# Modulation vectors made on token partitions, a last gate loaded behind the gathers, and unread matmuls on TensorE

## The chip, the cores and the metric

One Trainium2 chip, all 8 of its cores, one launch. Each core computes the output of 64 of the 512 tokens and needs nothing from the others, so there is no exchange between cores. The metric is the device time of the slowest core in microseconds. Everything is float32.

## The reference

One layer over x (512 x 1024) with a context prefix (256 x 1024). Cut to what matters here:

```python
sh1, sc1, gt1, sh2, sc2, gt2 = split(silu(c) @ w_mod + b_mod, 6)      # w_mod: 1024 x 6144
hx = rms_norm(x, g_pre1) * (1 + sc1) + sh1
zx = hx @ w_in                                                     # u, v, q, kv, gates ga and gb
o_a = chunk_sgu(u, v, ...)            # spatial gating
o_b = attend(q, k, v)                 # latent attention over 768 keys
y = (sigmoid(ga) * (o_a @ w_pa) + sigmoid(gb) * (o_b @ w_pb)) @ w_o
x = x + gt1 * rms_norm(y, g_post1)
hx2 = rms_norm(x, g_pre2) * (1 + sc2) + sh2
# peer: 8 heads; per token and head the 16 best of 16384 experts by product keys
q = hx2 @ w_pq;  s1 = q[:128] @ k1.T;  s2 = q[128:] @ k2.T;  top 16 of the sums
act = gelu(u_exp[idx] . hx2);  p = sum(softmax(top) * act * v_exp[idx])
x = x + gt2 * rms_norm(p, g_post2)
```

The context tokens use a modulation of their own (from c_ctx), but only sh1 and sc1 of it.

## The kernel before

**Weights.** All weights are streamed from HBM by SyncE's queue, in pieces of mostly 1 MiB (128 partitions x 2048 floats), in the fixed order `LOADS`. They land in 12 slots of `raw` and, before `pq0`, in two or three slots of the ring `uv` too. `places()` gives each piece its slot; a load into a used slot waits until TensorE has used the piece before it (`piece_used`, counted in the order `USED`).

**TensorE's order is written out by hand.** A chunk of 1024 output columns goes through `wide`: four quarters of two k tiles, each k tile a matmul for the left 512 columns into rows 0 to 63 of a PSUM bank and one for the right 512 into rows 64 to 127 ("a pair": 64 tokens on either half). A chunk of 512 columns goes through `half` twice. The six modulation vectors are twelve 512 chunks `mod0` to `mod11`, with `silu_c` (32 columns, two of them real) as the stationary operand: four k tiles side by side in the array. Their result is stacked by k group; ScalarE copies it (`stack`, L730), TensorE adds the groups and brings features onto partitions (`turn`, L441), and VectorE adds the bias into `modT` (`take_mod`, L934). Three vectors of the second half (a2 = (1 + sc2) * g_pre2, gt1 * g_post1, sh2), and later gt2 * g_post2, are then brought back to token partitions, where every one of 64 tokens sees the same row: VectorE makes eight diagonal tiles (`set_vec`, L1066), and TensorE multiplies them by ones (`spread`, L432), and ScalarE copies the result.

**Stages.** Key latents, attention (up to about 118 us), then `mod8`, `gb`, `mod9`, `pa`, `mod4`, `mod5`, `pb`, `mod6`, `mod7` and the turn of m. Then `o` (L405), the norm of y (square on ScalarE L858, sum over the two halves on TensorE L663, root on ScalarE), x1, the norm of x1, h2 (L1108), its turn (L424), `pq0` (L385), its turn, `scored(0)` (L675), and on VectorE the top-16 search `choose(0)`, which ends in the expert numbers `idx` (L1156). `mod10` and `mod11` stand on TensorE in the shadow of that search.

**Gathers.** 64 slots (4 head pairs x 16). GpSimd gathers slot n (1 MiB: a u row and a v row per token and head) into `uv[n % 8]` as soon as TensorE has released slot n - 8 (`uv_used`). VectorE forms the dot products (L1176), ScalarE the gelu (L910), VectorE a diagonal tile of the weights (L1183), and TensorE adds weight times v row into bank 6 with one pair of matmuls (L710). `pq2`, `pq3` and the other searches are threaded between slots. The last slot's gather is cut in two, u rows and v rows. Then the norm of the result: square (L918), sum (L715), root, and the output `y_out` (L1205, L1208) by two DMAs.

PSUM: banks 0 and 1 alternate for the chunks in `PROJ` (`stack_bank`), banks 2 and 3 for the `TURNS`; a bank is written again only when `stack_read` or `turn_read` says that it was read.

Of the kernel before, what the change touches and what calls it, by code (L numbers as in the profile page):

```python
# [16 lines left out]
U32 = mybir.dt.uint32  # L17
# [43 lines left out]
GT2_AT, NAT_AT, GATE_AT = 9, 38, 44  # L61

C_BMOD, C_C, C_PRE1, C_POST1, C_PRE2, C_POST2, C_GQ, C_GKV, C_SGU, C_END = 0, 48, 64, 72, 80, 88, 96, 98, 99, 107
# [3 lines left out]
ORDER = ["mod2", "mod3", "mod0", "mod1", "latent", "v0", "uq", "uk", "v1", "u", "ga", "mod8", "gb", "mod9", "pa", "mod4", "mod5", "pb", "mod6", "mod7",  # L68
         "o", "pq0", "pq1", "mod10", "mod11", "pq2", "pq3"]

LOADS = ["mod2", "mod3", "latent", "mod0", "mod1", "uq", "uk", "v0"] + ORDER[ORDER.index("v1"):ORDER.index("gb")] + ["uv"] + ORDER[ORDER.index("gb"):]
WIDE = ("u", "ga", "gb", "pa", "pb", "o")
parts = lambda c: 1 if c in ("uk", "uv") else 4 if c in WIDE else 2
pieces = lambda chunks: [(c, h) for c in chunks for h in range(parts(c))]
USED = pieces(ORDER)
USED.insert(USED.index(("gb", 2)), ("uv", 0))
PIECE_AT = {p: i for i, p in enumerate(USED)}

PROJ = [c for c in ORDER if c not in ("latent", "uq", "uk")]
# [3 lines left out]
SPREADS = ["a2", "gt1", "sh2", "gt2"]  # L83

def places():

    held, count, slot_of, load_of, before = {}, {}, {}, {}, {}  # L90
    for n, (c, h) in enumerate(pieces(LOADS)):
        free = [*range(N_RAW)]
        if n < pieces(LOADS).index(("pq0", 0)):
            free += [N_RAW + 5, N_RAW + 6]
            if n >= pieces(LOADS).index(("u", 2)):
# [24 lines left out]
def layer(nc, inp, out):  # L120
    with ExitStack() as top:
# [49 lines left out]
        diag_vec = over("diag_vec", "small", 0, [P, KD, P])  # L171
        h2n = over("h2n", "small", 4 * K4, [P, D])
        x1_nat = over("x1_nat", "small", 8 * K4, [P, CH])
        sh2_nat = over("sh2_nat", "small", 10 * K4, [P, CH])
        x_nat = over("x_nat", "small", 12 * K4, [P, CH])
        a2_nat = over("a2_nat", "small", 15 * K4, [P, CH])
        gt1_nat = over("gt1_nat", "small", 17 * K4, [P, CH])
# [7 lines left out]

        gt2_nat = over("gt2_nat", "raw", 2 * K4, [P, CH])
        y_out = over("y_out", "raw", 4 * K4, [P, CH])
        y_sq = over("y_sq", "raw", 6 * K4, [P, CH])
# [14 lines left out]
        silu_c = sb("silu_c", [P, KD, COLS])  # L203
        modT = sb("modT", [P, 48, 2])
        a1 = sb("a1", [P, KD, 2])
        a2 = sb("a2", [P, KD])
        gt1 = sb("gt1", [P, KD])
        gt2 = sb("gt2", [P, KD])
# [13 lines left out]
        h2T = over("h2T", "sga", 0, [P, KD, OWN])  # L222
        mT = over("mT", "uT", 0, [P, KD, OWN])
# [18 lines left out]
        expert_last = sb("expert_last", [P, 1])  # L242
        idx = sb("idx", [P, SLOTS], U32)
        idx_last = sb("idx_last", [P, 2], U32)
# [58 lines left out]
        def _(sp):  # L303
            sp.dma_start(vecs[:, :], inp["vecs"]).then_inc(sem("vecs_in"), 16)
            for c, h in pieces(LOADS):
                i = PIECE_AT[c, h]
                if BEFORE[i] is not None:
# [5 lines left out]
                src = inp[c][h]  # L313
# [4 lines left out]
                if c == "uk":  # L318
                    for name, table in (("rope_k", rope_k[:, :, :, :].rearrange("p a b c -> p (a b c)")), ("rope_q", rope_q[:, :, :].rearrange("p a b -> p (a b)")),
                                        ("wsT", wsT[:, :, :].rearrange("p a b -> p (a b)")), ("kT", kT[:, :, :].rearrange("p a b -> p (a b)")), ("iota", iota[:, :])):  # L320
                        sp.dma_start(table, inp[name]).then_inc(sem("small_in"), 16)

# [5 lines left out]
        def _(pool):  # L328
            nc.gpsimd.memset(silu_c[:, :, :], 0.0).then_inc(sem("zeros_set"), 1)
# [23 lines left out]
            for n in range(SLOTS):  # L353
# [7 lines left out]
                if n < SLOTS - 1:  # L361
                    nc.gpsimd.indirect_dma_start(out=uv[:, n % N_UV, :], out_offset=None, in_=inp["experts"],  # L362
                                                 in_offset=bass.IndirectOffsetOnAxis(ap=idx[:, n:n + 1], axis=0)).then_inc(uv_in[n % N_UV], 16)
            pool.wait_ge(sem("idx_last_set"), 2)

            for i, arrived in enumerate((uv_in[n % N_UV], sem("last_v_in"))):
                nc.gpsimd.indirect_dma_start(out=uv[:, n % N_UV, i * D:(i + 1) * D], out_offset=None, in_=inp["experts"].rearrange("e (i d) -> (e i) d", i=2),
                                             in_offset=bass.IndirectOffsetOnAxis(ap=idx_last[:, i:i + 1], axis=0)).then_inc(arrived, 16)

        @block.tensor  # L370
        def _(pe):
# [23 lines left out]
            def wide(c, quarters, tokens):  # L395

                b = PROJ.index(c) % 2
                for q in quarters:
                    if q == 0:
                        stack_free(c)  # L400
                    piece_loaded(pe, c, q)
                    w = loaded(c, q).rearrange("p (k n) -> p k n", k=2)
                    for k in range(2 * q, 2 * q + 2):
                        for h in range(2):
                            last = nc.tensor.matmul(half_rows(h, b), tokens[:, k, 0:OWN], w[:, k % 2, h * CH:(h + 1) * CH], start=k == 0, stop=k == KD - 1)  # L405
                    last.then_inc(piece_used, 1)

# [18 lines left out]

            def spread(c):

                pe.wait_ge(sem("vec_set"), SPREADS.index(c) + 1)
                turn_free(c)  # L430
                for h in range(2):
# [855 lines left out]
```

## Time and profile before

| | |
|---|---|
| median of 3 runs | 429.41 us (428.94 to 453.13) |
| profiled execution | 429.57 us |
| its span, slowest core | 427.4 us (cores 423.2 to 427.4) |
| TensorE busy, weight loads busy | 74%, 29% |
| VectorE, ScalarE, GpSimd busy | 43%, 19%, 21% |
| read from HBM | 138.31 MB, 324 GB/s over the span |
| mean granted TensorE clock of the slowest core | 0.780 |

### The profile page before, as it was taken

Reading aid. Unit: us, or ns where it says so; the run is one execution under the profiler, and the core shown is the slowest. Engines: PE = TensorE matmul, PEld = TensorE weight load, DVE = VectorE, ACT = ScalarE, POOL = GpSimd, SP = SyncE. Lnnn points to the kernel's source line nnn. Section 1 sums busy time; section 2 is a strip of 40 time slices with the busy share of each in tenths; the row PEclk is TensorE's granted clock in tenths of the full one; section 3 lists DMA queues with packets and bytes.
Section 4 is the critical chain, followed back from the end, with each engine's and each line's share of the span. In section 5 each row is a group of like instructions: output and inputs, shape, how many; then the busy total and the mean of one; then the engine's idle time right before and its main releaser. Section 6 shows DMA issues by size and latency. Waiting matters only on the chain.

```text
span 427.4 us, 3664 instructions; the slowest of 8 cores (423.2 to 427.4 us)
## 1 busy us (share of the span) xinstructions
PE 318.2 (74%) x1294; PEld 122.0 (29%) x1294; DVE 185.1 (43%) x449; ACT 83.2 (19%) x191; POOL 88.7 (21%) x79
## 2 busy tenths in 40 slices
PE   1769999999997999858915756688555666666663
PEld 0259657634344433313411211113000111010110
DVE  0077524213320102130818858945686454444453
ACT  1034114251422210121410300311003001000002
POOL 1040000000000000000062423434443443443400
PEclk9999999999999999697955966585655565555566
DMA  8999999999999999999999999999999999999991
GB/s 205 326 342 347 309 353 338 332 333 349 344 317 351 340 344 329 340 345 350 314 321 324 343 330 346 343 344 334 337 305 331 340 341 343 343 340 344 340 307 29
DMA packets 20420, 138.81 MB, mean 325 GB/s; under 512 B 2545, under 2 KB 2993, under 8 KB 4274
## 3 DMA queue, kind: packets, MB, share of 16 engines
q1 hardware_dynamic: 10816, 71.27, 49.9%
q0 software_dynamic: 9360, 67.11, 46.4%
q10 hardware_dynamic: 226, 0.20, 0.2%
q8 instruction: 10, 0.16, 0.1%
q14 instruction: 8, 0.07, 0.1%
HBM read 138.31 MB, written 0.26 MB: 324 GB/s over the span
## 4 chain that ended last, share of the span: by engine, by line
PE 45%; DMA 40%; DVE 6%; issue 4%; ACT 2%; POOL 1%; SPq 0%; DVEq 0%; ACTq 0%; POOLq 0%
DMA uv<-in_experts,idx 37%; PE PS L385 11%; PE PS L405 10%; PE PS L462 4%; PE PS L710 4%; DMA raw<-in_mod 3%; PE PS L441 3%; PE PS L577 2%; PE PS L576 2%; POOL uv L362 1%; PE PS L616 1%; DVE wkv L293 1%; PE PS L432 1%; PE PS L506 1%; DVE uv L1176 1%
## 5 line engine op out<-in xcount | busy, mean ns | idle before, releaser
L710 PE MATMUL PS<-uv,diag 128*64 128x512 f32 x256 | 112.9, 982 | 76.2 <-DVE diag L1183 76.2
L362 POOL DMA_INDIRECT uv<-in_experts,idx x63 | 80.0, 1269 | 290.2 <-DVE idx L1156 184.2
L1176 DVE SCALAR_TENSOR_TENSOR uv<-uv,h2n 128x1024 f32<-128x1024 f32 x64 | 78.4, 1225 | 82.3 <-DMA uv<-in_experts,idx 81.8
L710 PEld LDWEIGHTS PS<-uv,diag 128*64 128x64 f32 x256 | 18.0, 189 | 162.3 <-DVE diag L1183 147.8
L910 ACT ACTIVATE dots<-dots 128x1 f32<-128x1 f32 x64 | 13.0, 203 | 176.3 <-DVE uv L1176 176.3
L385 PE MATMUL PS<-raw,silu_c 128*32 128x512 f32 x184 | 26.5, 680 | 11.5 <-DMA raw<-in_mod 11.5
L934 DVE TENSOR_TENSOR modT<-PS,vecs 128x8 f32<-128x8 f32 x12 | 2.0, 166 | 64.5 <-PE PS L441 64.5
L462 PE MATMUL PS<-wkv,xT_all 128*128 128x192 f32 x96 | 19.3, 364 | 3.2 <-DVE wkv L293 3.2
L385 PE MATMUL PS<-raw,h2T 128*64 128x512 f32 x64 | 20.2, 785 | 0.8 <-ACTq L744 0.8
L1183 DVE TENSOR_SCALAR diag<-stacked_i,dots,gate_w 128x64 f32<-128x64 f32 x64 | 19.9, 311 | 1.1 <-ACT dots L910 1.1
L462 PEld LDWEIGHTS PS<-wkv,xT_all 128*128 128x128 f32 x96 | 18.1, 216 | 6.5 <-DMA xT_all<-in_xT_all 4.8
L730 ACT COPY stk<-PS 128x512 f32<-128x512 f32 x16 | 9.4, 585 | 50.0 <-PE PS L385 50.0
L405 PE MATMUL PS<-raw,hT 128*64 128x512 f32 x80 | 18.4, 597 | 0.0
L441 PEld LDWEIGHTS PS<-pick,stk 128*128 128x128 f32 x96 | 13.9, 222 | 13.1 <-ACT stk L730 7.3
L441 PE MATMUL PS<-pick,stk 128*128 128x2 f32 x96 | 14.8, 276 | 2.1 <-ACT stk L730 2.1
L1026 DVE TENSOR_REDUCE top_s<-PS 128x1 f32<-128x768 f32 x4 | 3.8, 957 | 17.8 <-PE PS L577 17.8
L957 DVE TENSOR_REDUCE ssum<-sq 128x128 f32<-128x1024 f32 x6 | 11.3, 1931 | 0.4 <-ACT sq L761 0.4
L385 PEld LDWEIGHTS PS<-raw,silu_c 128*32 128x32 f32 x184 | 4.6, 114 | 23.1 <-issue 19.7
L385 PE MATMUL PS<-raw,hT 128*128 128x512 f32 x24 | 11.1, 605 | 0.0
L385 PEld LDWEIGHTS PS<-raw,h2T 128*64 128x64 f32 x64 | 5.9, 185 | 14.8 <-issue 13.5
L405 PE MATMUL PS<-raw,mT 128*64 128x512 f32 x32 | 9.1, 732 | 0.0
L405 PEld LDWEIGHTS PS<-raw,hT 128*64 128x64 f32 x80 | 5.4, 136 | 9.9 <-issue 9.8
(227 smaller groups left out, 312.0 us busy)
## 6 DMA issues: line engine op xcount, KB each, us to landing
raw<-in_mod SPq DMA_DIRECT2D x23, 1024.0 KB, 23.5
raw<-in_pq SPq DMA_DIRECT2D x8, 1024.0 KB, 31.9
raw<-in_ga SPq DMA_DIRECT2D x4, 1024.0 KB, 24.3
raw<-in_o SPq DMA_DIRECT2D x4, 1024.0 KB, 26.6
xT_all<-in_xT_all SPq DMA_DIRECT2D x3, 1024.0 KB, 24.9
raw<-in_v SPq DMA_DIRECT2D x3, 1024.0 KB, 18.7
raw<-in_u SPq DMA_DIRECT2D x3, 1024.0 KB, 18.8
raw<-in_gb SPq DMA_DIRECT2D x3, 1024.0 KB, 28.9
```

What stands on the lines that cost most here:

```text
L362: nc.gpsimd.indirect_dma_start(out=uv[:, n % N_UV, :], out_offset=None, in_=inp["experts"], in_offset=bass.IndirectOffsetOnAxis(ap=idx[:, ...
L385: last = nc.tensor.matmul(stack_bank(c)[rows, :], columns[:, k, 0:width], w[:, k - h * HALF, :], start=k < groups, stop=k >= KD - groups)
L405: last = nc.tensor.matmul(half_rows(h, b), tokens[:, k, 0:OWN], w[:, k % 2, h * CH:(h + 1) * CH], start=k == 0, stop=k == KD - 1)
L441: last = nc.tensor.matmul(turn_bank(c)[:, n * width:(n + 1) * width], stacked(c)[:, n * P:(n + 1) * P], adds, start=True, stop=True)
L462: last = nc.tensor.matmul(kv_bank(t // 2)[:, t % 2, :], xT_all[:, t // 2, k, t % 2 * P:(t % 2 + 1) * P], wkv[:, int(t >= NXT), k, :], star ...
L576: nc.tensor.matmul(PS[:, b + n, 0:k1 - k0], q, ckvT[:, k0:k1], start=True, stop=False)
L710: last = nc.tensor.matmul(half_rows(h, 6), diag[:, n % 8, :], uv[:, n % N_UV, D + h * CH:D + (h + 1) * CH], start=n == 0, stop=n == SLOTS - 1)
L730: nc.scalar.copy(stacked(c), stack_bank(c)).then_inc(stack_read[PROJ.index(c) % 2], 1)
L910: nc.scalar.activation(dots[:, n:n + 1], dots[:, n:n + 1], ACT.Gelu_apprx_tanh).then_inc(sem("acts_set"), 1)
L957: nc.vector.tensor_reduce(ssum[:, t * P:(t + 1) * P], sq[t % 2][:, :, :].rearrange("p k t -> p t k"), AX.X, ALU.add).then_inc(sem("ssum_se ...
L1176: nc.vector.scalar_tensor_tensor(out=u, in0=u, scalar=1.0, in1=h2n[:, :], op0=ALU.mult, op1=ALU.mult, accum_out=dots[:, n:n + 1]).then_inc ...
L1183: nc.vector.tensor_scalar(diag[:, n % 8, :], stacked_i[:, :], dots[:, n:n + 1], gate_w[:, n:n + 1], ALU.mult, ALU.mult).then_inc(sem("diag ...
```

## The change

Each part in words, then the core of the diff.

- **Vectors on token partitions.** sc2, gt1, sh2 and gt2 become wide chunks of 1024 columns, with `silu_w` (silu(c) repeated over 64 columns) as the stationary operand, so that their result stands on token partitions at once. The bias comes first into the bank, by two matmuls that spread a row of `rows_in` (14 rows: four biases and three gains, `spread_rows`). The gains g_pre2, g_post1, g_post2 are spread in the same way and copied by ScalarE; VectorE then multiplies from the bank. Stacks, turns, `take_mod` and diagonal tiles of `mod4` to `mod11` go away. Only `mod0` to `mod3` stay.
- **`o` inside the shift.** Two quarters of `sh2` stand ahead of `o`, two behind it, between the norm sums.
- **Last gate behind the gathers.** gt2 has five pieces (three of 1 MiB, two of half of that). The first is loaded ahead of `pq2` and used at slot 38; the other four are loaded when gather 62 has landed, and their 12 matmuls stand behind the last norm sum. `y_out` is then (gate from the bank) * z + x1. The last gather is no longer cut in two.
- **Unread matmuls.** `busy(n)` issues n pairs of matmuls into bank 7, which nobody reads: one ahead of mT, two behind each quarter of `o`, several between and behind the norm sums, and in the last ten slots three pairs behind each slot's product (one behind the last).
- The curve of `ga` on ScalarE moves ahead of the wait for `pv_full`.

```diff
-TURNS = ["mod2", "mod3", "mod0", "mod1", "u", "mod8", "mod9", "x", "mod4", "a2", "mod5", "mod6", "gt1", "mod7", "m", "sh2", "h2", "pq0", "pq1", "mod10", "mod11",
-         "pq2", "pq3", "gt2"]
+ORDER = ["mod2", "mod3", "mod0", "mod1", "latent", "v0", "uq", "uk", "v1", "u", "ga", "sc2", "gb", "pa", "gt1", "pb", "sh2", "o", "pq0", "pq1", "pq2", "pq3", "gt2"]
+late = [("gt2", h) for h in range(1, 5)]
+USED = pieces(*ORDER[:ORDER.index("sh2")]) + pieces("sh2")[0:2] + pieces("o") + pieces("sh2")[2:4] + pieces("pq0", "pq1", "pq2", "pq3", "gt2")
+TURNS = ["mod2", "mod3", "mod0", "mod1", "g_pre2", "u", "g_post1", "x", "g_post2", "m", "h2", "pq0", "pq1", "pq2", "pq3"]
...
+                if (c, h) == late[0]:
+                    sp.wait_ge(uv_in[(SLOTS - 2) % N_UV], 16 * ((SLOTS - 2) // N_UV + 1))
...
+            def busy(pairs):
+                for i in range(2 * pairs):
+                    nc.tensor.matmul(half_rows(i % 2, 7), ones[:, 0:OWN], xT_own[:, :, :].rearrange("p k t -> p (k t)"), start=True, stop=True)
...
+            def spread_rows(c, b, stop):
+                for h in range(2):
+                    last = nc.tensor.matmul(half_rows(h, b), ident[0:ROWS, ROW_OF[c] + h:ROW_OF[c] + h + 1].to_broadcast([ROWS, OWN]), rows_in[:, :], start=True, stop=stop)
+                return last
...
+            spread("g_pre2")
...
-            half("mod8", 0, silu_c, COLS)
+            wide("sc2", (0, 1), silu_w)
             turn_nat("u", u_nat, "u_set")
-            half("mod8", 1, silu_c, COLS)
+            wide("sc2", (2, 3), silu_w)
...
             wide("gb", (0, 1), hT)
-            turn("mod8")
+            spread("g_post1")
...
-            mod("mod9")
...
-            turn("mod9")
...
             wide("pa", (2, 3), uT)
-            mod("mod4")
-            half("mod5", 0, silu_c, COLS)
-            turn("mod4")
-            spread("a2")
-            half("mod5", 1, silu_c, COLS)
+            wide("gt1", (0, 1), silu_w)
+            spread("g_post2")
+            wide("gt1", (2, 3), silu_w)
             pe.wait_ge(sem("ob_set"), 1)
-            wide("pb", (0, 1), obT)
-            turn("mod5")
-            wide("pb", (2, 3), obT)
-            mod("mod6")
-            half("mod7", 0, silu_c, COLS)
-            turn("mod6")
-            spread("gt1")
-            half("mod7", 1, silu_c, COLS)
-            turn("mod7")
+            wide("pb", range(4), obT)
+            wide("sh2", (0,), silu_w)
             turn_nat("m", gb_nat, "m_set")
-            spread("sh2")
+            wide("sh2", (1,), silu_w)
+            busy(1)
             pe.wait_ge(sem("mT_set"), 1)
-            wide("o", range(4), mT)
+            for q in range(4):
+                wide("o", (q,), mT)
+                busy(2)
...
             norm_sums(0)
+            wide("sh2", (2,), silu_w)
+            busy(1)
             norm_sums(1)
+            busy(1)
+            wide("sh2", (3,), silu_w)
+            busy(2)
...
             turn_nat("h2", h2_nat, "h2_set")
+            busy(1)
             pe.wait_ge(sem("h2T_set"), 1)
             proj("pq0", h2T)
+            busy(1)
             turn("pq0")
...
-            mod("mod10")
             scored(1)
-            mod("mod11", between="mod10")
-            turn("mod11")
...
-                if n == NAT_AT:
-                    spread("gt2")
+                if n == GATE_AT:
+                    wide("gt2", (0,), silu_w)
...
                 last.then_inc(sem("uv_used"), 1)
+                if n >= HOT_FROM:
+                    busy(3 if n < SLOTS - 1 else 1)
...
             last.then_inc(sem("y_ssq"), 1)
+            wide("gt2", range(1, 5), silu_w)
...
+            proj_done(dve, "sh2")
+            chain(nc.vector.scalar_tensor_tensor(out=h2_nat[:, :], in0=spare[:, :], scalar=st(S_NR + 1), in1=stack_bank("sh2"), op0=ALU.mult, op1=ALU.add))
...
+            chain(nc.vector.scalar_tensor_tensor(out=z[:, :], in0=bank(6), scalar=st(S_YR), in1=g2_nat[:, :], op0=ALU.mult, op1=ALU.mult))
+            proj_done(dve, "gt2")
+            chain(nc.vector.tensor_tensor(z[:, :], stack_bank("gt2"), z[:, :], ALU.mult))
+            nc.vector.tensor_tensor(y_out[:, :], z[:, :], x1_nat[:, :], ALU.add).then_inc(sem("out_done"), 1)
```

## Rows read from the trace of the kernel before

**Rows 1.** The page, 40 equal slices of the span (10.69 us each)
```profile
PEclk9999999999999999697955966585655565555566
DMA  8999999999999999999999999999999999999991
GB/s 205 326 342 347 309 353 338 332 333 349 344 317 351 340 344 329 340 345 350 314 321 324 343 330 346 343 344 334 337 305 331 340 341 343 343 340 344 340 307 29
```

**Rows 2.** DMA view: queues (packets, MB, share), issues with us to landing
```profile
q1 hardware_dynamic: 10816, 71.27, 49.9%
q0 software_dynamic: 9360, 67.11, 46.4%
...
uv<-in_experts,idx POOLq DMA_INDIRECT x63, 17.7
...
vecs<-in_vecs SPq DMA_DIRECT2D x1, 53.5 KB, 2.6
```

**Rows 3.** Windows: busy us of each engine, clock, DMA share, GB/s
```profile
180.00:182.00 2.00, 2.00 (x10) 0.65 (x8) 0.00 (x0) 0.00 (x0) 0.00 (x0) 0.76 0.96 340
205.00:213.00 8.00, 7.32 (x54) 3.40 (x50) 7.45 (x30) 4.15 (x7) 0.00 (x0) 1.00 1.00 309
213.00:216.00 3.00, 2.29 (x17) 1.37 (x16) 0.55 (x4) 2.15 (x3) 2.09 (x3) 0.85 0.97 311
416.00:417.00 1.00, 0.38 (x2) 0.00 (x0) 0.84 (x1) 0.00 (x0) 0.00 (x0) 1.00 0.25 102
```

**Rows 4.** Chain that ended last: start us, us, what
```profile
113.89 3.58 PE PS L405 x16
...
134.33 0.98 PE PS L441 x8
...
140.73 1.85 PE PS L385 x16
...
155.80 1.01 PE PS L432 x4
...
175.04 1.97 PE PS L432 x4
177.01 8.91 PE PS L405 x32
```

**Rows 5.** Order of time, 184 to 216 us; in brackets idle before
```profile
186.69 0.28 PE L663 MATMUL PS<-stat,stacked_i 128*64 128x1 f32 x4 [0.79 <-ACT squares_out L858]
...
189.28 0.28 PE L663 MATMUL PS<-stat,stacked_i 128*64 128x1 f32 x4 [2.31 <-ACT squares_out L862]
...
190.98 0.97 PE L424 MATMUL PS<-ident,h_nat 128*128 128x128 f32 x4 [1.42 <-DVE h_nat L1108]
...
192.74 6.25 PE L385 MATMUL PS<-raw,h2T 128*64 128x512 f32 x16 [0.79 <-ACTq L744]
...
194.50 0.24 PEld L385 LDWEIGHTS PS<-raw,h2T 128*64 128x64 f32 x2 [0.62 <-issue]
195.35 0.24 PEld L385 LDWEIGHTS PS<-raw,h2T 128*64 128x64 f32 x2 [0.62 <-issue]
...
203.33 0.37 ACT L882 COPY s_cur<-PS 128x256 f32<-128x256 f32 x1 [2.14 <-PE PS L675]
...
212.91 0.17 DVE L1156 SCALAR_TENSOR_TENSOR idx<-chosen 128x16 uint32<-128x16 f32 x1
```

**Rows 6.** SyncE's queue in order of time: start us, us of issuing
```profile
180.47 7.71 SPq L314 DMA_DIRECT2D raw<-in_pq  x4
```

**Rows 7.** Order of time, 395 to 428 us
```profile
396.07 1.97 PE L710 MATMUL PS<-uv,diag 128*64 128x512 f32 x4 [1.45 <-DVE diag L1183]
...
419.76 1.90 PE L710 MATMUL PS<-uv,diag 128*64 128x512 f32 x4 [0.65 <-DVE diag L1183]
...
421.70 0.60 ACT L918 ACTIVATE y_sq<-PS 128x512 f32<-128x512 f32 x1 [0.83 <-PE PS L710]
...
424.20 0.52 SPq L324 DMA_DIRECT2D out<-y_out  x1
```

More of the change, by code:

```diff
@@ L72 @@
[L72 to L75, printed above, removed]
+GATE_AT = 38
+HOT_FROM = SLOTS - 10
+C_BMOD, C_C, C_PRE1, C_GQ, C_GKV, C_SGU, C_END = 0, 16, 32, 40, 42, 43, 51
+ROW_OF = {"sc2": 0, "gt1": 2, "sh2": 4, "gt2": 6, "g_pre2": 8, "g_post1": 10, "g_post2": 12}
+ROWS = 14
+ORDER = ["mod2", "mod3", "mod0", "mod1", "latent", "v0", "uq", "uk", "v1", "u", "ga", "sc2", "gb", "pa", "gt1", "pb", "sh2", "o", "pq0", "pq1", "pq2", "pq3", "gt2"]
@@ L76 @@
+WIDE = ("u", "ga", "gb", "pa", "pb", "o", "sc2", "gt1", "sh2")
+parts = lambda c: 1 if c in ("uk", "uv") else 4 if c in WIDE else 5 if c == "gt2" else 2
+pieces = lambda *chunks: [(c, h) for c in chunks for h in range(parts(c))]
+late = [("gt2", h) for h in range(1, 5)]
+USED = pieces(*ORDER[:ORDER.index("sh2")]) + pieces("sh2")[0:2] + pieces("o") + pieces("sh2")[2:4] + pieces("pq0", "pq1", "pq2", "pq3", "gt2")
 USED.insert(USED.index(("gb", 2)), ("uv", 0))
 PIECE_AT = {p: i for i, p in enumerate(USED)}
+LOADS = pieces("mod2", "mod3", "latent", "mod0", "mod1", "uq", "uk", "v0") + [p for p in USED[PIECE_AT["v1", 0]:] if p not in late and p != ("gt2", 0)]
@@ L222, in layer @@
         h2T = over("h2T", "sga", 0, [P, KD, OWN])
+        y_out = over("y_out", "sgb", 0, [P, CH])
+        y_sq = over("y_sq", "sga", 0, [P, CH])
         mT = over("mT", "uT", 0, [P, KD, OWN])
@@ L360, in _ @@
                     pool.wait_ge(sem("uv_used"), n - N_UV + 1)
[L361 to L368, printed above, removed]
+                nc.gpsimd.indirect_dma_start(out=uv[:, n % N_UV, :], out_offset=None, in_=inp["experts"],
+                                             in_offset=bass.IndirectOffsetOnAxis(ap=idx[:, n:n + 1], axis=0)).then_inc(uv_in[n % N_UV], 16)
         @block.tensor
@@ L400, in wide @@
                         stack_free(c)
+                        if c in ROW_OF:
+                            spread_rows(c, b, stop=False)
                     piece_loaded(pe, c, q)
                     w = loaded(c, q).rearrange("p (k n) -> p k n", k=2)
-                    for k in range(2 * q, 2 * q + 2):
+                    ks = range(2 * q, 2 * q + 2) if c != "gt2" or q < 3 else [q + 3]
+                    for k in ks:
                         for h in range(2):
-                            last = nc.tensor.matmul(half_rows(h, b), tokens[:, k, 0:OWN], w[:, k % 2, h * CH:(h + 1) * CH], start=k == 0, stop=k == KD - 1)
+                            last = nc.tensor.matmul(half_rows(h, b), tokens[:, k, 0:OWN], w[:, k - ks[0], h * CH:(h + 1) * CH], start=k == 0 and c not in ROW_OF, stop=k == KD - 1)
                     last.then_inc(piece_used, 1)
+            def busy(pairs):
+                for i in range(2 * pairs):
+                    nc.tensor.matmul(half_rows(i % 2, 7), ones[:, 0:OWN], xT_own[:, :, :].rearrange("p k t -> p (k t)"), start=True, stop=True)
             def mod(c, between=None):
@@ L1156, in choose @@
                     nc.vector.scalar_tensor_tensor(out=idx[:, mine], in0=chosen[:, 0, :], scalar=float(NK), in1=chosen[:, 1, :], op0=ALU.mult, op1=ALU.add).then_inc(sem("idx_set"), 1)
-                    if j == PAIRS - 1:
-                        last = slice(TOP - 1, TOP)
-                        chain(nc.vector.scalar_tensor_tensor(out=expert_last[:, :], in0=chosen[:, 0, last], scalar=float(NK), in1=chosen[:, 1, last], op0=ALU.mult, op1=ALU.add))
-                        for i in range(2):
-                            nc.vector.tensor_scalar(idx_last[:, i:i + 1], expert_last[:, :], 2.0, float(i), ALU.mult, ALU.add).then_inc(sem("idx_last_set"), 1)
                     dve.wait_ge(sem("soft_out"), j + 1)
```

121 lines of the change are left out of this document (39 added, 82 removed).

## The prediction

> **What bounds the kernel now.** I read the page's slices first. The DMA digits stand at 9 from the second slice to the last but one, while the granted clock falls to about half of full speed in the second half [rows 1]. So the transfers never rest. Two queues carry them: 71.3 MB of weights and tables on SyncE's queue, 67.1 MB of gathered experts on GpSimd's [rows 2]. The gathers wait for the expert numbers, so it is weights first, then gathers. In the windows they are still at full share, with 309 and 311 GB/s, where the one gives way to the other, from 205 to 216 us [rows 3]; in the middle of the gathers the slices say some 340.
>
> The chain of waits tells a second story. From 15 us to 213 us it runs almost wholly through TensorE, with no DMA wait in it [rows 4]. Both are true: the weights drain at about 215.6 us (the first 20 slices of 10.69 us add up to 70.6 MB at 213.7 [rows 1], some 0.7 MB short of the weights and tables), and the first expert numbers are written at 212.91 [rows 5]. The two limits meet within 3 us of each other. So two things set the moment the gathers can end: the bytes ahead of them, and the moment the expert numbers exist. Whichever is later counts. From the numbers to the end of DMA work (416.2 us, where the share drops to 0.25 [rows 3]) it is 416.2 - 213.1 = 203.1 us, and after that comes a tail of 11.2 us. The profiled execution took 429.57 us, 2.2 us more than its span of 427.4, and the median of the three shown is 429.41, the same within noise.
>
> **Bytes.** Nothing is loaded less; 3 MiB of the last gate (3.15 MB) go from before the gathers to behind gather 62. At 340 GB/s that is 9.2 us off the byte limit: weights would drain at about 206 us. That is the possible gain. It is worth something only if the expert numbers come 9 us earlier too. I checked the ring: the last weights but the late ones need slots freed by the first and third piece of `o`, at about 177 and 185 us. SyncE's queue now issues the last `pq` pieces from 180.47 on [rows 6] with some 25 us of transfers ahead of them, so 18 us or more remain and the DMA does not starve. The pieces of `o` land at about 165 to 175 us by their place in the byte order, before TensorE asks for them. So no matmul before the gathers waits for data, and every one that is added in TensorE's order counts unless it sits in a wait for another engine.
>
> **TensorE up to `o`.** Two matmuls side by side on both row halves (a pair) take 3.58 / 4 = 0.895 us at full clock [rows 4]. From 118.3 to the start of `o` at 177.0 are 58.7 us. Removed: six `mod` chunks at 1.85 = 11.1, six turns at 0.98 = 5.9, three spreads 1.01 + 1.01 + 1.97 = 4.0, and the waits that they and the late `ga` curve cause, gaps in the same chain, 2.7 + 0.7 + 1.4 = 4.8; together 25.8. Added: `sc2`, `gt1` and half of `sh2` at 20 pairs = 17.9, three row spreads and three spreads of gains at 0.9 = 5.4, one unread pair 0.9; together 24.2. The added adds on VectorE are two of about 0.7 us beside TensorE. The small vector work that goes was beside TensorE as well. `o` starts at 177.0 - 1.6 = 175.4.
>
> **`o` and the norms.** `o` took 8.91 us [rows 4], since the clock was at half until 181 (0.76 over 180 to 182) [rows 3]. Now its last matmul has 8 pairs of its own and 6 unread ones before it: 14 x 0.895 = 12.5 us, so it ends at 187.9, against 185.95 (+2.0). Behind it TensorE still has two unread pairs (1.8 us), where the squares needed only 0.75 (the first norm sum stands at 186.69 [rows 5]), and the first norm sum follows at 189.8, +3.1. The second sum came 2.6 us after the first, at 189.28; now a quarter of `sh2` and an unread pair, 2.7 to 3.0 us, stand ahead of it: +3.4. Then one pair, another quarter of `sh2` and two pairs (4.5 us) stand ahead of the turn of h2, which came 1.7 us after the second sum at 190.98 [rows 5]: it starts at about 197.6 (+6.6). `pq0` gives back 6.25 - 3.6 = 2.7 us by running at full clock; its unread pair costs 0.3 beyond the stack copy. The rest up to the expert numbers is unchanged: s_cur at 207.4 instead of 203.33, the numbers at 217.0 instead of 212.91 [rows 5]. With a pair at 0.86 instead of 0.895 it would be 1 us less. So the numbers come **4 us later** (3 to 5), and the 9 us of bytes are spent in an idle DMA from 206 to 219. The gathers end at 416.2 + 4 = 420.
>
> **The gathers.** Nothing in them gets shorter. The `gt2` piece at slot 38 adds three pairs against the one of the old spread; it delays one release by 4 us, with five or six gathers queued (17.7 us from issue to landing [rows 2] at 3.1 us each), so nothing. On POOL nothing else is moved; only the zeros at its start go, and they lay beside the first load. ScalarE's second curve for the wide columns lies there too, and the 14 rows of gains on SyncE's queue are 28 KB among the tables. The split of the last gather goes, same bytes.
>
> **The last ten slots.** This is the largest term. Before, the weights of slot 54 reach TensorE at 396.07, 20.1 us before the DMA ends, and the last product starts at 419.76 [rows 7]. TensorE now has in slots 54 to 62 four pairs each and one in 63: 37 pairs. At the start it is at half clock; one matmul of `pq0` there took 0.855 us (194.50 to 195.35 [rows 5]), 1.71 a pair. Taking as much cold work as `pq0` did, three pairs in 5.3 us, 34 pairs remain at 0.86 to 0.895: 29.2 to 30.4 us. It ends at 396.07 + 35.1 = 431.2 on the old scale, 15.0 us after the DMA end, where it ended at 421.7, 5.5 after. Four pairs a slot are 3.5 us, a gather is 3.1: the filler does not fit, and the arrears are never worked off. Queued behind it are the last products, and for them waits ScalarE's square. Cost **9.5 us** (8 to 11).
>
> The Trainium skill, "TensorE: Matmul & The Clock Gate", section "Wait — 56ns, not 53.3ns?", has 215.7 ns for a warm matmul of 512 columns. Four of the profile's records to a pair would make 0.863 us a pair, an estimate; by it the last ten slots end 0.5 us sooner than my middle value. By its section "What's actually happening" a TensorE kept busy is granted 2.4 GHz, one left idle 1.2; the clock in this trace agrees (half after the pauses round 174, full from 181 [rows 3]). Taken alone, for slots that all fit, that rule would make the last product and the gate's 12 matmuls some 6 us shorter than at half clock, as 7 pairs at 1.71 against 0.895 give; my sum takes them at full clock already.
>
> **The tail.** The old one: last product ends 421.66, square 421.70, `y_out` to the queue at 424.20, end 427.4 [rows 7]. New: square and sum 0.8 + 0.3, then the 12 matmuls of `gt2` behind them, 6 pairs = 5.3 us, two VectorE steps 0.7 + 0.7 with gaps 0.15, and the same 3.2 us to the end. The late pieces: issued after gather 62, 3.15 MB at 340 GB/s = 9.3 us and 2 to 3 us before it, as a small load alone needed 2.6 [rows 2]; all in at about 9.5 us after the DMA end of the gathers (8 to 12), so they are hidden behind the unread matmuls' arrears. End of DMA + 15.0 + 1.1 + 5.3 + 1.55 + 3.2 = + 26.2, against + 11.2.
>
> Sum: 427.4 + 4 + 15.0 = 446.4 of span, with 2.2 around it 448.6. I forecast **448.5 us, 4.4% slower**. Its own bounds are 442 to 454.
>
> **Rivals.**
> 1. The fillers are free: TensorE would have stood waiting for data at the same places. Were the pieces of `o` late by 4 us or more against my byte count, the unread pairs in it would only fill. Against it: no piece is waited for in the chain. The numbers then come by 206, the gathers end at the byte limit 416.2 - 9.2 = 407, the tail is set by the late gate (9.5 + 0.9 + 1.55 + 3.2 + 1 = 16): 423 + 2.2 = 425, within 2% on the fast side. This is the other side; it decides as soon as a wait on a load shows ahead of each `o` quarter. Chance 0.13.
> 2. Only the last ten slots fit (a slot's arrival slower than 3.5 us, or shorter unread matmuls), the start of the gathers slips as said: 420 + 16 + 2.2 = 438. At the 2% border (I take 2% as what a measurement can tell from no change). Chance 0.10.
> 3. The reverse: the start is early (byte limit), but the last ten slots pay: 407 + 26.2 + 2.2 = 435.5. Chance 0.07.
> 4. The clock does not rise in the last slots: 37 pairs x 1.71 = 63 us instead of 35: 477. Against it: it rose by 181 in `o` [rows 3] after some 6 us without a pause. Chance 0.02.
>
> **How the numbers follow.** My case has 0.68. Range 433 to 455: it takes in my case's bounds, rivals 2 and 3 and leaves out 1 and 4. Faster by over 2%: 0.04, a part of rival 1 with a faster gather rate; within 2%: 0.20, the rest of it and parts of 2 and 3; slower 0.76.
>
> **What would show it.** Right: `o` spread over some 14 us at full clock; a hole in the DMA slices around 210 us; expert numbers near 217; in the last ten slots TensorE busy without a pause, each product behind four pairs, the last one 15 us after the last gather landed; then 5 us of `gt2` matmuls with their pieces long landed. Wrong: waits on loads in front of `o`'s quarters; unread pairs well under 0.86 us; the last product within 6 us of the last gather.

## The result, and the profile after

| | before | changed |
|---|---|---|
| median | 429.41 us | 446.23 us |
| ratio, 95% interval | | 1.0388 (1.0358 to 1.0417) |
| span of the slowest core | 427.4 us | 443.1 us |
| spans of all cores | 423.2 to 427.4 | 440.1 to 443.1 |
| mean granted clock, slowest core | 0.780 | 0.818 |

Slower by 3.9%, with TensorE at a *higher* clock. Executions in which one die ran longer at a lower granted clock than the other are left out of every ratio and every median, here and below. The forecast was 448.5 us, in a range of 433 to 455.

The page's slices of the changed kernel, 11.08 us each, beside [rows 1]:

```profile
PEclk9999999999989999999657565756555575658999
DMA  8999999999999999994199999999999999999980
GB/s 232 337 336 344 331 344 342 335 336 347 342 343 333 341 331 347 339 339 159 38 305 339 342 345 342 346 338 339 314 326 347 341 345 335 342 339 337 302 290 24
```

The DMA had no idle slice between its first and its last before. Now slices 19 and 20 carry 159 and 38 GB/s: the weights have drained and no expert number exists. The first gathered bytes move at 220 us, 3.3 us behind the numbers, where before the last weights still ran while the gathers began. The clock is near full (nines and one 8) up to slice 19, and again from slice 38. The windows of [rows 3] (busy us of PE, PEld, DVE, ACT, POOL; clock; DMA share; GB/s) show the same hole, 309 GB/s turned into 17 in the second line; the first line is the stretch of the norms, in which the clock before stood at 0.79 on this core:

```profile
186.00:202.00 16.00, 16.00 (x84) 5.50 (x82) 3.21 (x6) 2.52 (x7) 0.00 (x0) 1.00 1.00 347
205.00:213.00 8.00, 6.85 (x37) 2.90 (x34) 5.23 (x26) 2.41 (x5) 0.00 (x0) 1.00 0.04 17
```

**`o` and the norms.** The chain of the changed kernel through `o` (L408 are its quarters, L414 the unread pairs; start, us). Four quarters and four fillers alternate, 1.72 us each, and none waits. [rows 4] had one piece of 8.91 us; now it is 12.0 us from the first quarter to the end of the last:

```profile
176.78 1.72 PE PS L408 x8
178.49 1.72 PE PS L414 x8
...
188.79 1.71 PE PS L414 x8
```

The same stretch in order of time, lines that answer to [rows 5]. The square of y starts at 188.84. The first norm sum (L668) follows at 190.34, the turn of h2 at 197.54 (190.98 before). `pq0` needs 3.61 us instead of 6.25, but the expert numbers stand at 216.66 instead of 212.91:

```profile
188.84 0.60 ACT L862 ACTIVATE squares_out<-PS 128x512 f32<-128x512 f32 x1 [14.17 <-PE PS L408]
...
190.34 0.23 PE L668 MATMUL PS<-stat,stacked_i 128*64 128x1 f32 x4
...
197.54 0.66 PE L432 MATMUL PS<-ident,h_nat 128*128 128x128 f32 x4
...
199.04 3.61 PE L385 MATMUL PS<-raw,h2T 128*64 128x512 f32 x16
...
216.66 0.17 DVE L1143 SCALAR_TENSOR_TENSOR idx<-chosen 128x16 uint32<-128x16 f32 x1
```

**The last ten slots.** The chain from slot 54 on (L717 is a slot's real product, L414 three unread pairs). Through eight slots the pattern repeats with a period of 3.43 us, and no slot waits for its diagonal tile or its gather. This is what arrears look like in a chain: the DMA has vanished from it, and only one engine is left, with most of its time in work that nobody reads:

```profile
398.53 1.97 PE PS L717 x4
400.50 3.22 PE PS L414 x12
403.73 0.86 PE PS L717 x4
404.58 2.58 PE PS L414 x12
...
431.19 0.86 PE PS L717 x4
432.05 0.86 PE PS L414 x4
...
433.13 5.23 PE PS L408 x24
```

**The tail**, in order of time, beside [rows 7]. The late pieces of the gate are asked for at 419.34, when gather 62 is in; the last dot product starts at 422.60. It is done before 424, but ScalarE's square waits till 432.10 for the product. The gate's 12 matmuls run behind it at full clock, 433.13 to 438.4; their pieces were all in by about 431 (DMA share 0.01 from 431 to 432), and the output goes out at 439.89:

```profile
419.34 3.45 SPq L320 DMA_DIRECT2D raw<-in_gt  x4
...
422.60 1.23 DVE L1156 SCALAR_TENSOR_TENSOR uv<-uv,h2n 128x1024 f32<-128x1024 f32 x1 [1.43 <-DMA uv<-in_experts,idx]
...
432.10 0.60 ACT L917 ACTIVATE y_sq<-PS 128x512 f32<-128x512 f32 x1 [6.52 <-PE PS L717]
...
438.45 0.69 DVE L1183 TENSOR_TENSOR z<-PS,z 128x512 f32<-128x512 f32 x1 [4.03 <-PE PS L408]
...
439.89 0.52 SPq L331 DMA_DIRECT2D out<-y_out  x1
```

Two intervals measure the tail on every core without regard to when its gathers ended: from the start of the last dot product to the start of the square ("arrears"), and from there to the issue of the output ("gate"). All cores of each profile, with the median of the eight:

| kernel | last dot to square | square to output |
|---|---|---|
| before | 3.6 to 3.9 us, median 3.8 | 2.5 us |
| changed | 9.5 to 11.0, median 10.1 | 7.8 |

### The profile page after: what moved, and what is told of

Same layout as the page of the kernel before. It is cut to its first block, busy times and chain, and to the rows that moved or that the text cites. A ratio compares the mean times of both kernels' runs of the same rounds, so it can differ in the third digit from the quotient of the medians.

```text
span 443.1 us, 3846 instructions; the slowest of 8 cores (440.1 to 443.1 us)
## 1 busy us (share of the span) xinstructions
PE 352.2 (79%) x1414; PEld 132.1 (30%) x1414; DVE 180.4 (41%) x434; ACT 79.0 (18%) x183; POOL 85.7 (19%) x77
## 4 chain that ended last, share of the span: by engine, by line
PE 57%; DMA 32%; DVE 5%; issue 4%; POOL 2%; SPq 0%; ACT 0%; DVEq 0%
DMA uv<-in_experts,idx 29%; PE PS L408 17%; PE PS L414 9%; PE PS L385 6%; PE PS L717 6%; PE PS L473 4%; DMA raw<-in_mod 3%; PE PS L452 2%; PE PS L438 2%; POOL uv L367 2%; PE PS L588 2%; PE PS L587 1%; PE PS L629 1%; DVE wkv L296 1%; PE PS L517 1%
## 5 line engine op out<-in xcount | busy, mean ns | idle before, releaser
L717 PE MATMUL PS<-uv,diag 128*64 128x512 f32 x256 | 105.2, 921 | 69.8 <-DVE diag L1163 69.6
L717 PEld LDWEIGHTS PS<-uv,diag 128*64 128x64 f32 x256 | 18.3, 182 | 145.7 <-DVE diag L1163 120.5
L414 PE MATMUL PS<-xT_own,ones 128*64 128x512 f32 x172 | 41.0, 601 | 0.0
L408 PE MATMUL PS<-raw,silu_all 128*64 128x512 f32 x112 | 29.4, 666 | 0.0
L385 PE MATMUL PS<-raw,silu_all 128*32 128x512 f32 x64 | 11.8, 830 | 11.1 <-DMA raw<-in_mod 11.1
L408 PE MATMUL PS<-raw,hT 128*64 128x512 f32 x88 | 20.2, 598 | 0.0
L414 PEld LDWEIGHTS PS<-xT_own,ones 128*64 128x64 f32 x172 | 12.3, 140 | 24.9 <-issue 24.9
L385 PE MATMUL PS<-raw,h2T 128*64 128x512 f32 x64 | 18.0, 710 | 0.0
L408 PEld LDWEIGHTS PS<-raw,silu_all 128*64 128x64 f32 x112 | 8.0, 149 | 18.4 <-issue 18.4
L956 DVE TENSOR_REDUCE ssum<-sq 128x128 f32<-128x1024 f32 x6 | 11.2, 1925 | 0.0
L385 PE MATMUL PS<-raw,hT 128*128 128x512 f32 x24 | 11.1, 605 | 0.0
L933 DVE TENSOR_TENSOR modT<-PS,vecs 128x8 f32<-128x8 f32 x4 | 0.7, 168 | 25.0 <-PE PS L452 25.0
L740 ACT COPY stk<-PS 128x512 f32<-128x512 f32 x8 | 4.7, 586 | 28.6 <-PE PS L385 28.5
L408 PEld LDWEIGHTS PS<-raw,hT 128*64 128x64 f32 x88 | 5.9, 136 | 11.2 <-issue 11.1
```

Of the source, the lines that this page charges most:

```text
L385: last = nc.tensor.matmul(stack_bank(c)[rows, :], columns[:, k, 0:width], w[:, k - h * HALF, :], start=k < groups, stop=k >= KD - groups)
L414: nc.tensor.matmul(half_rows(i % 2, 7), ones[:, 0:OWN], xT_own[:, :, :].rearrange("p k t -> p (k t)"), start=True, stop=True)
L717: last = nc.tensor.matmul(half_rows(h, 6), diag[:, n % 8, :], uv[:, n % N_UV, D + h * CH:D + (h + 1) * CH], start=n == 0, stop=n == SLOTS - 1)
L956: nc.vector.tensor_reduce(ssum[:, t * P:(t + 1) * P], sq[t % 2][:, :, :].rearrange("p k t -> p t k"), AX.X, ALU.add).then_inc(sem("ssum_se ...
```

## The experiments

The kernels ran on three chips, the first four on the first of them. Each chip ran the kernel before as well. On the first chip that took 429 to 431 us in four executions and 434 to 435 in six, so ratios are rough there and the profiles say more. On the second chip it took 436.0 us (12 runs), so those four kernels are compared with each other and by ratio only. On the third it took 429.2.

### The fillers of the last ten slots, alone in the kernel before

`busy` is defined as in the changed kernel.

```diff
...
                 last.then_inc(sem("uv_used"), 1)
+                if n >= SLOTS - 10:
+                    busy(3 if n < SLOTS - 1 else 1)
```

> The kernel before, with the unread matmuls of the last ten slots alone. The theory (four pairs a slot don't fit between two gathers): 37 pairs from slot 54 on take 33 to 34 us where the old ten products took 25.6, so the last product ends 8 us later, and the whole takes 437.5 us (436 to 439). The rival (the pairs only fill waits, and a warm TensorE shortens the last product): 428.5 us.

Measured: ratio 1.015 (1.007 to 1.023), so 3 to 10 us; 2% lies inside the interval, and by time alone the case is unclear. The profiled execution took 439.4 us, the lowest 437.4 against the lowest 429.1 of the kernel before. TensorE (start, us) and the last lines of the tail:

```profile
397.73 1.98 PE L714 MATMUL PS<-uv,diag 128*64 128x512 f32 x4 [1.06 <-DVE diag L1189]
399.49 3.71 PE L410 MATMUL PS<-xT_own,ones 128*64 128x512 f32 x12
...
430.50 1.02 PE L714 MATMUL PS<-uv,diag 128*64 128x512 f32 x4
```

```profile
420.04 1.22 DVE L1182 SCALAR_TENSOR_TENSOR uv<-uv,h2n 128x1024 f32<-128x1024 f32 x1
...
431.57 0.60 ACT L924 ACTIVATE y_sq<-PS 128x512 f32<-128x512 f32 x1 [8.56 <-PE PS L714]
```

From the start of slot 54's product (397.73) to that of slot 63's (430.50) are 32.8 us; before it was 23.7 [rows 7]. From the last dot to the square are now 11.1 to 12.7 us over the cores, against 3.6 to 3.9: **8 us in this interval (medians 12.0 and 3.8), and the fillers are the only edit**. The fillers are not free, which the interval shows and the ratio alone would not; they did shorten the last product from 1.90 to 1.02 us.

### The changed kernel without them

```diff
-                if n >= HOT_FROM:
-                    busy(3 if n < SLOTS - 1 else 1)
```

> The changed kernel without the unread matmuls of the last ten slots. If the terms of the prediction simply add, 9.5 us go: 436.7 us. If the late gate is next in line (its last piece lands at 431 us of the profile, and its 12 matmuls then meet a TensorE at half clock, up to 10 us), only 2 to 3 us go: 443.5 us. Fillers that cost nothing: 446.2 us, unchanged.

Measured: 442.26 us, 4.0 less than the changed kernel's 446.23, which was not run beside it; ratio to the kernel before on this chip 1.015 (1.012 to 1.018). Tail, and the gate's matmuls on TensorE:

```profile
421.54 1.23 DVE L1154 SCALAR_TENSOR_TENSOR uv<-uv,h2n 128x1024 f32<-128x1024 f32 x1 [0.73 <-DMA uv<-in_experts,idx]
...
425.43 0.60 ACT L915 ACTIVATE y_sq<-PS 128x512 f32<-128x512 f32 x1 [0.91 <-PE PS L717]
...
436.06 0.52 SPq L331 DMA_DIRECT2D out<-y_out  x1
```

```profile
423.41 1.97 PE L717 MATMUL PS<-uv,diag 128*64 128x512 f32 x4 [1.35 <-DVE diag L1161]
...
426.40 8.09 PE L408 MATMUL PS<-raw,silu_all 128*64 128x512 f32 x24
```

The square comes 3.6 to 3.9 us behind the last dot, as before: 6 us of arrears are gone. But on this core the 12 gate matmuls now take 8.09 us instead of 5.35 (the same view of the changed kernel), at half clock till 432; on two of the other cores they wait for their pieces. Square to output grows from 7.8 us to between 9.0 and 10.8. From last dot to output the median of the cores falls from 17.9 to 13.6 us, by 4.4, which agrees with the 4.0 between the two chips. The two ratios, 1.039 and 1.015, would make it 10, since most executions of the kernel before took 434 us here. So two terms of the prediction don't add: of 9.5 us, only 4 come back, since the late gate is next in line.

### The changed kernel without the pairs in `o`

```diff
             for q in range(4):
                 wide("o", (q,), mT)
-                busy(2)
```

> The changed kernel without the two unread pairs behind each quarter of o. The theory (each pair in o is on the path): the expert numbers come 6.5 us earlier, at 210.2 instead of 216.7 us, the hole in the DMA shrinks from 16 us to 9, and the whole takes 439.7 us. The rival (a wait on something else hides them): unchanged, 446.2 us.

Measured in one execution, so there is no interval: 442.86 us. The expert numbers of the eight cores stand at 209.8 to 212.7 us, median 210.7, against 215.5 to 216.7, median 216.5: 5.7 us earlier. The pairs in `o` were on the path. The time fell by 3.4 us only, where 6.5 were expected: the spans of the eight cores have a median of 436.5 us, but the slowest took 441.0. It is the core that had the clock at 0.79 from 116 to 132 us, the latest numbers (212.7) and the longest way from last dot to square (12.3 us, median 10.0).

### Without any unread pair ahead of the gathers

```diff
-                busy(2)                # behind each quarter of o
...
-            busy(1)                    # ahead of mT, behind sh2 quarter 2, the second norm sum, the turn of h2, pq0
...
-            busy(2)                    # behind sh2 quarter 3
```

> The changed kernel without any unread pair ahead of the gathers. The theory: 6.5 us of those in o and some 2.9 us of the others, numbers at 207.3 us, just behind the 206 us at which the weights have drained; 436.8 us. If the fillers round the norms kept the clock up, pq0 runs at half clock for a while and 2 to 3 us come back: 439.5 us. The rival of the free fillers: 446.2 us.

Measured: profiled execution 440.2 us, lowest 437.8, ratio 1.0145 (1.0065 to 1.0226). Numbers at 206.8 to 211.7, median 208.3: 8.1 us earlier, where 9.4 were expected. The two latest cores are those that lost the clock twice, from 116 to 132 (0.79) and in the norms (0.89 from 186 to 202; 1.00 on the other six). On core 1, one of the six, TensorE has these real pauses, in brackets:

```profile
182.06 0.28 PE L666 MATMUL PS<-stat,stacked_i 128*64 128x1 f32 x4 [0.79 <-ACT squares_out L855]
...
184.65 0.28 PE L666 MATMUL PS<-stat,stacked_i 128*64 128x1 f32 x4 [0.54 <-ACT squares_out L859]
...
187.78 0.66 PE L432 MATMUL PS<-ident,h_nat 128*128 128x128 f32 x4 [1.08 <-DVEq L1088]
```

They are 0.5 to 1.1 us each. A pair is 0.86 us: one fits into the longest of them, two fit into none. And six of eight cores kept the full clock without any filler, where in the kernel before none did (0.61 to 0.81). The quarters of `sh2` between the sums are real work in the same place and the likely reason; no run leaves them out alone.

### Two pairs a slot instead of three

```diff
-                    busy(3 if n < SLOTS - 1 else 1)
+                    busy(2 if n < SLOTS - 1 else 1)
```

It ran twice, first on the second chip, then on the third, beside the unaltered changed kernel.

> The changed kernel with two unread pairs in each of the last ten slots instead of three. The theory: three pairs a slot are 2.6 us at full clock, under the 3.1 us of a gather, so no arrears are left at the last slot; the last product ends 6 us earlier, the clock stays up for the gate's matmuls, and the landing of the late pieces at 431 us sets the end: 440 us (439 to 441.5). If arrears are not the cause, the same 446 us.

> The changed kernel itself, unaltered, so that the other kernels of this call have it on the same chip: 1.038 of the kernel before (1.035 to 1.042).

> Two unread pairs a slot instead of three, beside the changed kernel on one chip. The profile on another chip had the last dot product 3.4 us ahead of the square, where the changed kernel has 10, but the gate's matmuls then wait for their pieces. The theory: 17.8 us from the last dot product to the output's issue become 13.2, so 4 to 5 us faster than the changed kernel beside it (ratio 1.028). If the arrears are not the cause: no difference between the two.

Measured on the third chip: changed kernel 446.59 us, 1.041 (1.038 to 1.044); two pairs 440.89, **1.029 (1.027 to 1.031)**: 5.7 us less. TensorE in its last slots:

```profile
421.72 1.03 PE L717 MATMUL PS<-uv,diag 128*64 128x512 f32 x4
422.58 1.89 PE L414 MATMUL PS<-xT_own,ones 128*64 128x512 f32 x8
424.29 1.03 PE L717 MATMUL PS<-uv,diag 128*64 128x512 f32 x4
...
426.61 1.94 PE L408 MATMUL PS<-raw,silu_all 128*64 128x512 f32 x8 [0.22 <-DMA raw<-in_gt]
...
433.21 1.08 PE L408 MATMUL PS<-raw,silu_all 128*64 128x512 f32 x4 [0.16 <-DMA raw<-in_gt]
```

A slot is 2.57 us of work, less than the 3.1 between gathers. From last dot to square are 3.2 to 4.4 us. Then the gate's matmuls, at full clock, stand waiting for their pieces ("DMA raw<-in_gt" in the brackets, on every core), here from 426.6 to 434: square to output 8.8 to 10.8. The landing of the late pieces sets the end.

On the second chip the same kernel took 452.9 us, ratio 1.041 (1.036 to 1.047). Its tail shows the same anatomy (3.0 to 3.9 us from last dot to square); but its expert numbers came at 218.5 to 226.0 us, with the granted clock below full in several slices of dense matmuls. The kernels without fillers lost less there (212.3 to 219.9). The miss of that expectation (440 us) is thus ahead of the gathers; why the clock fell on that chip was not tried.

### The gate loaded ahead of the gathers

```diff
-LOADS.insert(LOADS.index(("pq2", 0)), ("gt2", 0))
-LOADS += late                                   # and the wait for gather 62
+LOADS = ... + USED[PIECE_AT["v1", 0]:]          # gt2 behind pq3
...
-                    wide("gt2", (0,), silu_w)
+                    wide("gt2", (0, 1), silu_w)
+                if n == GATE_AT + 4:
+                    wide("gt2", (2, 3, 4), silu_w)
...
-            wide("gt2", range(1, 5), silu_w)
```

With the unread pairs, and then without any; beside them the changed kernel without any pairs.

> The changed kernel with all of gt2 loaded behind pq3 and multiplied at slots 38 and 42; the unread matmuls stay. The theory: its 3.15 MB fill the hole in the DMA from 205 to 220 us and cost nothing, the gathers end as before, and the tail loses the 12 matmuls but keeps the arrears: 446.2 - 4 = 442 us. The rival (the bytes ahead of the gathers cost 9 us): 451 us.

> The same without any unread matmul: what is left of the change are the vectors on token partitions and o inside the shift. The byte limit of 215.6 us is back and the numbers come by 208 to 212 us, so the gathers end as in the kernel before, with a tail 0.7 us longer: 430 us (428.5 to 431.5). If the vector part itself gains by earlier numbers: 425 us; if wide chunks cost more than they save: 433 us.

> The changed kernel without any unread matmul. The runs so far give 7.6 us for those ahead of the gathers and 3.8 us for those of the last ten slots (the 6.6 us by which the last product comes earlier, less 2.9 us for the gate's matmuls at half clock). If the two are independent: 446.2 - 11.4 = 434.8 us, still slower than before by some 5 us, which is then the late gate's tail against its bytes. The rival, that the fillers were the whole loss: 429.5 us or less.

| second chip | median | ratio to before (interval) | last dot to square, to output |
|---|---|---|---|
| early gate, fillers | 452.3 us | 1.040 (1.034 to 1.047) | 9.7 to 11.3, 3.8 us |
| late gate, no filler | 444.1 | 1.019 (1.013 to 1.025) | 3.9, 9.2 to 13.1 |
| early gate, no filler | 438.4 | **1.005 (1.002 to 1.009)** | 3.5 to 3.9, 3.8 to 3.9 |

The last two differ in the place of the gate alone: 3 MiB behind the gathers cost 5.7 us when nothing else is in the way, and the interval from square to output shows where (median 9.9 against 3.9). The last row is the change reduced to the vectors on token partitions and `o` inside the shift: half a per cent slower than before, which is less than the 2% counted as a difference, though its interval is clear of 1. 1.3 us of it are the two VectorE steps more behind the square (3.8 against 2.5 us). Both kernels without filler came out slower than expected: 1.019 where 434.8 us meant 1.012, and 1.005 at the upper edge of 428.5 to 431.5 us. The first row's 452.3 missed its 442 ahead of the gathers, as the two-pair kernel did on this chip (numbers at 217.5 to 225.8); its interval from square to output, 3.8 us, is the 4 us shorter that was expected.

### One spread moved

```diff
-            spread("g_pre2")           # ahead of the sv matmuls
...
             wide("sc2", (0, 1), silu_w)
+            spread("g_pre2")
             turn_nat("u", u_nat, "u_set")
```

> The changed kernel with the spread of g_pre2 (a stationary operand of 14 rows) moved from ahead of the sv matmuls to behind the first half of sc2. In the changed kernel five of eight cores fell to half clock at about 121 us though TensorE had no pause, right behind a row spread, 16 short matmuls and another row spread. If that sequence is the cause: granted clock 1.00 on all cores from 116 to 132 us, expert numbers by 215.6 us on all, total 1 us less. If it is not: five cores or so at 0.89 again, same time.

Measured, third chip: 1.037 (1.034 to 1.041) against the changed kernel's 1.041 beside it, 2.0 us by the medians (444.54 and 446.59), with overlapping intervals, so a gain in time is not shown. The clock from 116 to 132 us is 1.00 on all eight cores (seven of eight had 0.89 beside it), and the numbers came at 213.9 to 216.0, median 215.2 against 216.5. One line, of the slowest core:

```profile
116.00:132.00 16.00, 16.00 (x78) 1.00 0.98 334
```

### The version that the runs point to

```diff
-late = [("gt2", h) for h in range(1, 5)]
+late = [("gt2", h) for h in range(3, 5)]        # 1 MiB; gt2 0 to 2 used at slots 38 and 42
...
-                if n >= HOT_FROM:
-                    busy(3 if n < SLOTS - 1 else 1)
+                if HOT_FROM <= n < SLOTS - 1:
+                    busy(2)
+            wide("gt2", (3,), silu_w)
...
-            wide("gt2", range(1, 5), silu_w)
+            wide("gt2", (4,), silu_w)
```

and no pairs ahead of mT and in `o`, one each behind `sh2` quarter 3, the turn of h2 and `pq0`, and the spread of g_pre2 moved.

> What the runs point to: no unread pairs in o, one each only in three waits round the norms, two pairs a slot in the last ten, the spread of g_pre2 moved, and only 1 MiB of the gate behind the gathers (3.1 us of bytes), half of its matmuls ahead of the last norm sum. Numbers at 208 to 212 us, weights drained at 212.5, gathers end 3 us sooner than in the kernel before, a tail of 12 to 14 us instead of 11.2: ratio to the kernel before 0.998 (0.993 to 1.008). The rival, that any part of the gate behind the gathers costs more than its bytes give back by 5 us: 1.01.

Measured: 427.44 us, ratio **0.9961 (0.9942 to 0.998)**; the kernel before beside it 429.17. Its page and its tail:

```profile
DMA  7999999999999999999999999999999999999972
GB/s 198 333 339 347 321 344 344 316 338 342 345 345 338 337 349 333 339 336 350 341 331 344 337 341 328 335 347 338 344 332 331 348 321 338 332 349 341 334 267 84
```

```profile
411.56 1.04 SPq L319 DMA_DIRECT2D raw<-in_gt  x2
...
414.04 1.23 DVE L1154 SCALAR_TENSOR_TENSOR uv<-uv,h2n 128x1024 f32<-128x1024 f32 x1 [0.65 <-DMA uv<-in_experts,idx]
...
418.13 0.60 ACT L915 ACTIVATE y_sq<-PS 128x512 f32<-128x512 f32 x1 [1.10 <-PE PS L714]
...
419.01 1.06 PE L407 MATMUL PS<-raw,silu_all 128*64 128x512 f32 x4
...
421.92 0.52 SPq L330 DMA_DIRECT2D out<-y_out  x1
```

The DMA has no hole ahead of the gathers: numbers at 206.4 to 207.5 us on every core (207.9 to 212.9 before), full clock on all cores from 116 to 132. The gate's last two pairs of matmuls take about 1 us each, one ahead of the last norm sum and one behind it, at 419.01. From last dot to output it is 3.2 to 4.5 and 3.8 us. It beats the changed kernel by some 19 us. Against the kernel before it is 0.4% faster: the interval is clear of 1, but it is one chip, and less than the 2% counted as a difference. Its parts were not run one by one, so no run says whether the small late gate or the two pairs in the last slots help in it.

## Why the prediction was right or wrong, point by point

- **The bound: two limits that meet.** Right. The weights drained at about 206 us, the numbers came at 216.66, and the saved bytes went into the hole in the slices. The changed kernel as it stood could not gain from them.
- **TensorE up to `o`.** Forecast 175.4, measured 176.78. The miss is the clock: on this core it fell to half at about 121 us without a pause of TensorE, and the first half of `sc2` took 5.35 us instead of 3.6. The prediction assumed full clock there.
- **`o` and the norms.** First norm sum forecast 189.8, measured 190.34; turn of h2 197.6, measured 197.54; numbers 217.0, measured 216.66. That the unread pairs in `o` are on the path is shown by leaving them out (5.7 us; 6.5 expected).
- **The last ten slots.** Mechanism right, size too high; this is the term that was mis-sized. 33.5 us from 398.53 to 432.05, forecast 35.1; a pair is 0.86 us, the lower of the two values taken, and the clock rose within three pairs. Slot 54 was reached at 398.53, 2.5 us later than before and not 4. The cost was given as 9.5 us: the last product 15 us behind the end of the gathers instead of 5.5. The last gather landed at 422.60, where the last dot product stops waiting for it; the last product ends 9.5 us behind that, 4 us more than before, so this sign of the prediction did not appear. The gathers ended some 2 us later than the 420.2 forecast and the last product 3.1 us earlier than the 435.2. Counted from last dot to square, the arrears cost 5.7 us on this core (9.5 against 3.8) and 6.3 in the medians; by themselves, in the kernel before, 8. Taking them out of the whole gave back 4 us with no filler and 5.7 with two pairs a slot, since the late gate stands behind them. The prediction had no such second figure.
- **The tail.** Forecast 11.2 us from the last product to the end, measured 443.1 - 432.05 = 11.0. That the late pieces were hidden behind the arrears is right in the changed kernel (no wait on them; all in some 9 us behind the last gather, forecast 9.5), and it is why taking the arrears away pays less.
- **Rivals.** The free fillers fell: in `o` by the trace and by leaving them out, in the last slots by the very first experiment. Of the case "only the last slots fit" there is now a kernel, two pairs a slot: 440.89 us, against 438 forecast. The reverse case, an early start with the last slots paying, is near the kernel without pairs ahead of the gathers: 438.5 us on the first chip, against 435.5. The fourth, a clock that stays low in the last slots, did not occur (0.86 us a pair).
- **The sum is nearer than its largest term.** The span came out at 443.1 us against 446.4. The clock loss at 121 us added 1.4 at the start of `o`, but that was made up by the numbers (0.3 early); the rest of the way to slot 54 took 1.2 off, the ten slots 1.6, the tail 0.2. Split as the profiles allow, the span grew by 15.7 us: 4.7 up to the start of the last dot product, 5.7 from there to the square, 5.3 from there to the output. The forecast split 19.0 into 4, 9.5 and 5.5. The first is too low and the second much too high, whichever mark is taken for the end of the gathers, so part of the nearness is luck. The first was taken as the delay of the numbers alone, though the gathers now start from an idle DMA; what that adds, and what the uncut last gather does, was not measured apart.

The Trainium skill, "TensorE: Matmul & The Clock Gate", section "Why this matters for your kernels", advises against idle gaps between bursts of matmuls, if they are long. The norms go that way: the clock was 1.00 on all cores with the gaps filled, and 0.61 to 0.81 in the kernel before, though its gaps there, on the slowest core, were only 0.8 to 2.3 us [rows 5]. The stretch at 121 us does not: the clock fell with no gap. There the measurement decides.

## What to carry to other kernels

Price an unread matmul like a read one: it is free only in a wait that is longer than it, and on an engine that serves a fixed arrival rate the filler and the work together must stay under the arrival interval (at 3.43 us a slot against 3.1 the arrears grew to 8 us, at 2.57 none built up; whether fillers that fit gain anything was not run side by side). Saved bytes ahead of a stage are worth only as much as the stage can start earlier; look for the hole in the DMA slices. Before crediting the removal of a late term, ask what stands next behind it: here 9.5 us became 4 to 6.

## What the runs showed that was not expected

**A clock that falls while TensorE never pauses.** The changed kernel, TensorE in order of time, and one-us windows (busy us and instructions, clock, DMA share, GB/s):

```profile
116.62 0.87 PE L594 MATMUL PS<-ident,probs 128*128 128x128 f32 x6
117.42 1.07 PE L438 MATMUL PS<-rows_in,ident 14*64 14x512 f32 x4
118.42 2.00 PE L620 MATMUL PS<-wsv,v_nat 128*128 128x64 f32 x16
120.35 1.07 PE L438 MATMUL PS<-rows_in,ident 14*64 14x512 f32 x4
121.36 5.35 PE L408 MATMUL PS<-raw,silu_all 128*64 128x512 f32 x16
```

```profile
120.00:121.00 1.00, 1.00 (x8) 1.00 0.96 328
121.00:122.00 1.00, 1.00 (x6) 0.89 1.06 344
122.00:123.00 1.00, 1.00 (x6) 0.50 0.92 303
```

Ahead of the fall stand the transposes of the probabilities (L594), a row spread with 14 rows of contraction, 16 short matmuls of 64 columns, and another row spread; TensorE counts as busy throughout. The kernel before has the transposes and the short matmuls too, but no row spreads, and kept 1.00 on six of eight cores in this stretch (0.96 and 0.98 on the others). In the changed kernel five of eight cores lost it, and seven of eight beside the moved spread on the third chip; with the first spread moved away all eight keep it, there and in the last version. So the first spread in that place is part of the cause. It is not the whole: on the second chip only two of eight cores fell in each of four kernels that have the same stretch. Which property of a spread matters is open.

**Cores that are more alike, not shown to be the fillers' doing.** Expert numbers before: 207.9 to 212.9 us, a spread of 5.0. Changed: 215.5 to 216.7, a spread of 1.2. In the last version, 206.4 to 207.5 with only three filler pairs. But the next profile of the changed kernel has a spread of 2.4 us, and the kernel before with fillers in the last ten slots alone, which change nothing ahead of the numbers, has 2.1.
